# Tokens before memory tokens, memory projections between the GLU chunks, longer and halved tap additions, and queries inside an attention

## The chip, the core and the metric

The kernel runs on one core of a Trainium2 chip. The time is the device time of one execution in microseconds. A core has TensorE (PE, matrix products), VectorE (DVE), ScalarE (ACT), GpSimd (POOL, here mostly an issuer of DMAs) and SyncE (SP, which here only issues loads). Each engine runs its own queue in order; semaphores order the engines against one another.

## What is computed

A two-layer decoder trunk over 1024 tokens of 1024 channels in fp32, with 256 memory tokens:

```python
mem_n = rms_norm(mem, mem_norm_g)
for l in range(2):
    h = rms_norm(x, mix_norm_g[l])
    mk, mv = split(mem_n @ w_mem_kv[l])             # 4 heads x 64 each
    mk = rms_norm(heads(mk), mem_k_norm_g[l])
    if l == 0:
        u = h @ w_in_a                              # 2*768 GLU columns, 256 memory queries
        c = a * sigmoid(gate)                       # Conformer GLU
        c = causal_depthwise_conv(c, width=31)      # 768 channels
        mixed = silu(layer_norm(c))
    else:
        u = h @ w_in_b                              # 512 stick-breaking queries, 256 memory queries
        mixed = stick_breaking_attention(rms_norm(q_sb), sb_k, sb_v)
    mem_out = memory_attention(rms_norm(q_mem), mk, mv)
    x = x + concat(mixed, mem_out) @ w_out
    x = x + hier_moe(rms_norm(x))                   # top-1 group, top-2 experts of 16
    if l == 0:
        sb_k, sb_v = split(rms_norm(x) @ w_kv)
```

## The kernel before

Every matrix product that needs accuracy is made of three: an fp32 operand is split into a high part (fp32r, made by ACT as a copy: `whi`, `hth`) and a low part (the rest, made by DVE: `wlo`, `htl`), and high x high, high x low, low x high are added in PSUM. Weights come in chunks of 2048 columns per partition, in the order of `CHUNKS`; SP loads them into two raw buffers, ACT splits the high part (L605), DVE the low part (L1020). On either engine a chunk's split is placed by hand with `advance(n)`. A raw buffer is loaded again once the low part before it is made, and a split buffer is written again once PE has used the chunk before it (`PREV`, `chunk_done`).

Normalised tiles of tokens go through PE transposes into the banks 0 and 1 of PSUM, alternating over one list of jobs (`JOBS`); ACT copies the high part out, DVE the low part, and a bank is free when both have done so. Tiles of 128 tokens x 256 columns (`TILES`) go to the banks 2 to 5 in turn, a tile waiting for the fourth one before it.

**Layer 0, mixing half.** The order before is: memory tokens are loaded, normalised and transposed; constants; four memory chunks (keys and values for both layers, two tiles each); then the eight token tiles (`nmix0`); then six GLU chunks of 128 channels, each in two halves of 512 tokens (L1782 to L1784; 48 products per half), with the eight tiles of memory queries (`qm`) ahead of the fourth. For each half ACT takes the sigmoid (L852) and DVE multiplies it into `cin` (L1369). The keys of both layers are transposed between the two halves of the first chunk.

The convolution of a channel tile has 31 taps. The first `PE_TAPS[c]` are products with diagonal matrices on PE (`conv_base`, L1760); for the next `ADD_TAPS[c]` ACT makes the products (L826) and POOL issues DMAs that add them up in SBUF (L550), one after the other into the same target, from two product buffers in turn; the rest, `V_TAPS[c]`, are multiply-adds on DVE (L1404) into two sums, which are added to each other (L1416) and to the DMA's sum (L1418). The GLU products, splits and norms that DVE does beside are put in after fixed taps (`glu_at`, `weights_at`, `HM0_AT`, `ATT_AT`). ACT's product of tap k waits until the addition of tap k-2 has landed, and it is in front of ACT's other work in the queue. From a point in channel 4 the memory attention's steps on DVE (`attention_steps`: maxima, outputs, low parts) are put between the taps. After the last GLU half PE does the heads of `hm0`, the scores of the first tile, the base of channel 5, the attention of eight token tiles, and the channel sums of the LayerNorm; `mean_ready` ends that.

**Layer 1, head.** After keys and values PE does eight tiles of memory queries (`qm`), eight of query chunk 0 (`qs`), the heads of `hm1`, eight of chunk 1, the heads of `hq0`, the memory attention, the heads of `hq1`, and then the stick-breaking attention (L1846). A step of the memory attention is: scores of the next tile (L1565), maxima (DVE, L1108), exponentials (ACT, L684), transposes of the weights (L1601), copies (ACT, L645), outputs (L1575), division (DVE, L1117), transposes of the outputs (L1583). The scores alternate between two pairs of banks; the weights have one buffer. `head_norm` (DVE, L1094 to L1099) normalises all eight tiles of a name at once.

Of the kernel before, what the change touches and what calls it, by code (L numbers as in the profile page):

```python
# [37 lines left out]
PE_TAPS = [0, 4, 4, 2, 4, 4]  # L38
ADD_TAPS = [5, 7, 7, 7, 7, 3]
# [4 lines left out]

def _tap(c, share):
    return c, V_TAPS[c][int(share * len(V_TAPS[c]))]


HM0_AT, ATT_AT = _tap(2, 0.78), _tap(4, 0.84)
# [79 lines left out]
JOBS += _nt("nmem", MT, True) + [(("cw",), False)] + _nt("nmix0", TT, True) + [(("mk", 0), False), (("mk", 1), False)]  # L129
JOBS += _hn("hm0") + _attn_jobs(0) + _nt("ffn0", TT, False) + _moe_jobs(0)  # L130
JOBS += _nt("nkv", TT, True) + _hn("hk0") + _hn("hk1")
JOBS += _hn("hm1") + _hn("hq0") + _attn_jobs(1) + _hn("hq1") + _nt("ffn1", TT, False) + _moe_jobs(1)
# [14 lines left out]
TILES += [(("qm", 1, 0, t), False) for t in range(TT)] + [(("qs", 1, c, t), False) for c in range(2) for t in range(TT)]  # L147
# [11 lines left out]
def trunk(nc, a, out):  # L159

    ctx = ExitStack()
    with ctx:
# [74 lines left out]
        C = region("region_c", [("X", [P, TT, D], F32)],  # L237
                   [("qmT0", [P, 2, T], F32), ("pb0", [P, 2, D], F32), ("pt0", [P, 2, D], F32), ("on0", [P, 2, MW], F32),
# [3 lines left out]
        E = region("region_e", [("memb", [P, MT, D], F32), ("mth", [P, KT, MEM], F32R), ("mtl", [P, KT, MEM], F32R),  # L242
                    ("cwr", [CW + 2, CC], F32), ("gr", [8, P], F32), ("mkraw", [P, 2, MT, MW], F32)],
# [8 lines left out]
        C["pb1"] = C["hb2"][:, 0:D].rearrange("p (o n) -> p o n", o=1)  # L252
        C["pt1"] = C["hb2"][:, D:2 * D].rearrange("p (o n) -> p o n", o=1)
# [67 lines left out]
        def halves(name, t, h):  # L321

            tok = slice(t * P, t * P + P)
            if name == "nmem":
                return [(0, 4, E["mth"][:, 4 * h:4 * h + 4, tok], E["mtl"][:, 4 * h:4 * h + 4, tok])]
# [12 lines left out]
        NT_BASE = {"nmem": 0, "nmix0": MT, "ffn0": MT + TT, "nkv": MT + 2 * TT, "ffn1": MT + 3 * TT}  # L338
        SQ_BASE = {"nmem": 0, "nmix0": MT, "ffn0": MT + TT, "nkv": MT + 2 * TT, "ffn1": MT + 3 * TT}
        GB = {"nmem": 1, "nmix0": 2, "ffn0": 3, "ffn1": 4}  # L340
# [4 lines left out]
        HB_BEFORE = {"nmix0": ("nmem", MT - 1, 1), "ffn0": ("hm0", 1, 1), "nkv": ("ffn0", TT - 1, 1),  # L345
# [9 lines left out]
        def score_banks(l, t):  # L355

            return 6 if l == 1 and t % 2 else 2
# [18 lines left out]
        def wait_added(eng, n):  # L376
            for k in range(2):
                if n + 1 - k >= 2:
                    eng.wait_ge(sem(f"tap_added{k}"), 16 * ((n + 1 - k) // 2))
# [27 lines left out]
        def _(sp):  # L407
# [34 lines left out]
            def load_x(src):  # L442
                for t in range(TT):
                    sp.dma_start(X[:, t, :], src[t * P:(t + 1) * P, :]).then_inc(sem(f"x_in{t}"), 16)
# [70 lines left out]
        def _(pool):  # L515
# [68 lines left out]
        def _(act):  # L584
# [45 lines left out]
            def stats(name, source, tiles, ready):  # L630

                for t in range(tiles):
                    ready(t)
                    m = SQ_BASE[name] + t
                    if t == 0 and name in HB_BEFORE:
                        act.wait_ge(xp_ready, JOB[HB_BEFORE[name]] + 1)
                    if m >= 1:
                        act.wait_ge(sem("sq_ready"), m)
                    act.activation(hb[:, 0:D], source(t), ACT.Square, accum_out=ssqx[:, t:t + 1]).then_inc(sem("sq_ready"), 1)
# [11 lines left out]
            def norm_out(name, tiles, next_gain=None):  # L651
                for t in range(tiles):
                    for h in range(2):
                        v = half_view((name, t, h))
                        out_hi((name, t, h), [(hi, v[:, k0:k1, :]) for k0, k1, hi, _ in halves(name, t, h)])
                if next_gain:
                    load_gain(next_gain)

            def tile_copy(key, dst):
                act.wait_ge(pj_ready, TILE[key] + 1)  # L660
                b = 2 + TILE[key] % 4
                act.activation(dst, PS[:, b, 0:WC], ACT.Copy).then_inc(pj_a, 1)
# [9 lines left out]

            def memory_attention(l):
                pb, pt, nb = C[f"pb{l}"], C[f"pt{l}"], 2 - l
                k0 = 6 if l == 0 else 4
                for t in range(TT + 1):
                    if t < TT:
                        act.wait_ge(sem("s_max"), l * TT + t + 1)
                        if t >= nb:
                            act.wait_ge(xp_ready, JOB["p", l, t - nb, 1] + 1)  # L680
                        if (l, t) == (0, 1):
                            act.wait_ge(sem("base_ready"), CT - 1)
                        for h in range(MH):
                            ins = act.activation(pb[:, t % nb, h * MEM:(h + 1) * MEM],  # L684
                                                 banks(score_banks(l, t))[:, h * MEM:(h + 1) * MEM], ACT.Exp,
                                                 bias=nmx[:, t, h:h + 1], accum_out=psm[:, t, h:h + 1])
                        ins.then_inc(sem("p_ready"), 1)
                        for h in range(2):
                            key = ("p", l, t, h)
                            if t >= nb and h == 0:  # L690
                                act.wait_ge(sem("pv_ready"), l * TT + t - nb + 1)
                            out_hi(key, [(pt[:, t % nb, h * 512:(h + 1) * 512], bank(JOB[key] % 2))])
                    if t >= 1:
                        key = ("o", l, t - 1)
                        v = bank(JOB[key] % 2)[:, 0:2 * P].rearrange("p (k t) -> p k t", k=2)
                        tok = slice((t - 1) * P, t * P)
                        dst = B["hth_b"][:, :, tok] if l == 0 else A["hth_a"][:, 4:6, tok]
                        out_hi(key, [(dst, v)])
# [74 lines left out]
            load_gain("nmem")  # L773


# [1127 lines left out]
```

## Time and profile before

| what | us |
| --- | --- |
| median of the runs (1437.55 to 1441.92) | 1438.14 |
| the profiled execution | 1435.99 |
| its span, first to last instruction | 1434.3 |
| busy in the span: PE, DVE, ACT, POOL | 1209.0, 885.0, 625.1, 232.4 |

The profile is one execution. Its rows name an engine, the line of the kernel, the operation, output and inputs, and in brackets how long the engine had been idle and what released it. Matmuls are pipelined, so that the busy time of one (0.28 us) is longer than the distance to the next (0.12 us): durations of a run of products are taken from the distance between two ends. The granted clock is TensorE's, 1.00 being 2.4 GHz.

### The profile page before, as it was taken

How to read it: one execution, taken by the hardware profiler on the slowest of the kernel's cores; microseconds unless marked ns; L12 is line 12 of the kernel's file. 1: busy time of each engine (PE TensorE's matmuls, PEld its weight loads, DVE VectorE, ACT ScalarE, POOL GpSimd, SP SyncE). 2: the span in 40 equal slices, each digit the busy share in tenths (PEclk: the TensorE clock that was granted, in tenths of full speed). 3: DMA queues.
4: the chain of work that ended last, by engine and by line, in shares of the span. 5: the costliest groups of instructions: out<-in, count | busy, mean ns of one | idle time of the engine just before them, and what ended most of it. 6: DMA issues, size and time to landing. Idle time of an engine off the chain costs nothing.

```text
span 1434.3 us, 20567 instructions
## 1 busy us (share of the span) xinstructions
PE 1209.0 (84%) x7857; PEld 1022.0 (71%) x7857; DVE 885.0 (62%) x1566; ACT 625.1 (44%) x1106; POOL 232.4 (16%) x175
## 2 busy tenths in 40 slices
PE   3899997978599947999929999978999993999990
PEld 2776785645299936888818999955878982888870
DVE  3659869959543465777757432343874447577765
ACT  4434223444621234666636323255672142566650
POOL 1001101100000004666400000000000001466320
PEclk9889998989899968999969999999999996999995
DMA  8315634520060137999956201000005132899968
GB/s 296 89 32 120 137 81 103 103 44 1 15 235 16 70 95 275 396 375 368 333 206 234 75 30 44 1 1 0 1 1 191 45 132 90 299 382 379 375 222 351
DMA packets 94937, 223.96 MB, mean 156 GB/s; under 512 B 25174, under 2 KB 56920, under 8 KB 84857
## 3 DMA queue, kind: packets, MB, share of 16 engines
q1 hardware_dynamic: 57312, 158.35, 30.6%
q0 software_dynamic: 22176, 49.32, 12.1%
q10 hardware_dynamic: 15352, 14.98, 3.0%
q8 instruction: 64, 1.05, 0.3%
q14 instruction: 33, 0.26, 0.1%
HBM read 189.04 MB, written 49.28 MB: 166 GB/s over the span
## 4 chain that ended last, share of the span: by engine, by line
PE 70%; DVE 12%; DMA 7%; issue 6%; ACT 5%; ACTq 0%; SPq 0%; DVEq 0%; POOLq 0%
PE PS L1530 8%; PE PS L1531 8%; PE PS L1532 8%; PE PS L1699 6%; PE PS L1687 4%; PE PS L1688 4%; PE PS L1689 4%; PE PS L1668 3%; PE PS L1782 3%; PE PS L1784 3%; PE PS L1783 3%; PE PS L1760 3%; DMA wraw<-in_moe_w_in 2%; PE PS L1507 2%; PE PS L1868 2%
## 5 line engine op out<-in xcount | busy, mean ns | idle before, releaser
L1530 PE MATMUL PS<-whi,hth_a 128*128 128x256 f32 x768 | 220.4, 287 | 15.9 <-DVE htl_a L1437 12.6
L1532 PE MATMUL PS<-whi,htl_a 128*128 128x256 f32 x768 | 218.6, 285 | 0.0
L1531 PE MATMUL PS<-wlo,hth_a 128*128 128x256 f32 x768 | 218.5, 285 | 0.0
L554 POOL DMA_INDIRECT xg<-hn,idx x62 | 64.6, 1042 | 837.7 <-DVE idx L1224 722.0
L1020 DVE TENSOR_TENSOR wlo<-wraw,whi 128x2048 fp32r<-128x2048 f32 (+1 forms) x81 | 182.5, 2256 | 16.6 <-ACT whi L605 16.6
L605 ACT ACTIVATE whi<-wraw 128x2048 fp32r<-128x2048 f32 (+1 forms) x81 | 152.2, 1883 | 89.2 <-PE PS L1532 56.8
L1530 PEld LDWEIGHTS PS<-whi,hth_a 128*128 128x128 f32 x768 | 147.3, 192 | 17.1 <-DVE htl_a L1437 13.5
L1687 PE MATMUL PS<-whi,xth 128*128 128x256 f32 x496 | 146.7, 296 | 2.9 <-ACT xth L645 2.9
L561 POOL DMA_INDIRECT ybuf<-ysb,idx x62 | 136.4, 2200 | 66.4 <-DVE ysb L1251 27.4
L1531 PEld LDWEIGHTS PS<-wlo,hth_a 128*128 128x128 f32 x768 | 146.7, 191 | 0.2 <-issue 0.2
L1532 PEld LDWEIGHTS PS<-whi,htl_a 128*128 128x128 f32 x768 | 146.2, 190 | 0.0
L1688 PE MATMUL PS<-wlo,xth 128*128 128x256 f32 x496 | 141.4, 285 | 0.0
L1689 PE MATMUL PS<-whi,xtl 128*128 128x256 f32 x496 | 140.7, 284 | 0.0
L1051 DVE TENSOR_TENSOR xtl<-PS,xth 128x512 fp32r<-128x512 f32 x124 | 80.1, 686 | 61.1 <-ACT xth L645 60.9
L1687 PEld LDWEIGHTS PS<-whi,xth 128*128 128x128 f32 x496 | 95.0, 191 | 4.2 <-ACT xth L645 3.7
L1668 PEld LDWEIGHTS PS<-ident,xg 128*128 128x128 f32 x496 | 66.0, 193 | 42.1 <-issue 39.5
L1689 PEld LDWEIGHTS PS<-whi,xtl 128*128 128x128 f32 x496 | 95.5, 193 | 0.0
L1688 PEld LDWEIGHTS PS<-wlo,xth 128*128 128x128 f32 x496 | 95.4, 192 | 0.0
L1310 DVE TENSOR_TENSOR X<-X,PS 128x256 f32<-128x256 f32 x64 | 26.9, 420 | 105.5 <-PE PS L1532 99.5
L645 ACT ACTIVATE xth<-PS 128x512 fp32r<-128x512 f32 x124 | 67.5, 603 | 54.8 <-PE PS L1668 54.8
L1507 PE MATMUL PS<-ident,hb 128*128 128x128 f32 x272 | 47.3, 326 | 48.1 <-issue 18.3
L1668 PE MATMUL PS<-ident,xg 128*128 128x128 f32 x496 | 67.7, 280 | 14.5 <-issue 12.4
(271 smaller groups left out, 2608.5 us busy)
## 6 DMA issues: line engine op xcount, KB each, us to landing
wraw<-in_moe_w_in SPq DMA_DIRECT2D x62, 1024.0 KB, 9.0
dn<-in_moe_w_down SPq DMA_DIRECT2D x32, 512.0 KB, 10.0
hb<-in_moe_w_down SPq DMA_DIRECT2D x30, 512.0 KB, 10.4
cv<-hb POOLq DMA_DIRECT2D x28, 512.0 KB, 4.5
X<-in_x SPq DMA_DIRECT2D x16, 512.0 KB, 10.5
hn<-hb ACTq DMA_DIRECT2D x16, 512.0 KB, 2.7
yg<-ybuf SPq DMA_DIRECT2D x8, 1024.0 KB, 11.8
wraw<-in_w_in_a SPq DMA_DIRECT2D x12, 512.0 KB, 5.4
```

The costliest lines, as they stand in the source:

```text
L561: pool.indirect_dma_start(out=ybuf[l], out_offset=bass.IndirectOffsetOnAxis(ap=idx[:, 1, ORDER[i]:ORDER[i] + 1], axis=0), in_=A["ysb"][:, ...
L605: act.activation(whi(m)[:, 0:w], wraw(m)[:, 0:w], ACT.Copy).then_inc(w_hi, 1)
L1020: dve.tensor_tensor(wlo(m)[:, w], wraw(m)[:, w], whi(m)[:, w].bitcast(F32), ALU.subtract).then_inc(w_lo, 1)
L1051: ins = dve.tensor_tensor(dst, src, hi.bitcast(F32), ALU.subtract)
L1530: pe.matmul(o, hi(k)[:, tok], whi(n)[:, ws], start=k == 0, stop=False)
L1531: pe.matmul(o, hi(k)[:, tok], wlo(n)[:, ws], start=False, stop=False)
L1532: ins = pe.matmul(o, lo(k)[:, tok], whi(n)[:, ws], start=False, stop=k == nk - 1)
L1668: ins = pe.transpose(PS[:, b, k * P:(k + 1) * P], A["xg"][:, i % XGB, at_:at_ + KT * (P - 1) + 1:KT], ident[:])
L1687: pe.matmul(o, xh, whi(n)[:, ws], start=k == 0, stop=False)
L1688: pe.matmul(o, xh, wlo(n)[:, ws], start=False, stop=False)
L1689: ins = pe.matmul(o, xl, whi(n)[:, ws], start=False, stop=k == KT - 1)
L1699: ins = pe.matmul(bank(y_bank(s, h)), E["sgm"][:, s % 2, 1, :], dn_buf(s)[:, h * 512:(h + 1) * 512], start=True, stop=True)
```

## The change

Layer 0: tokens are loaded first, four of eight tiles ahead of weight chunk 0; the first GLU half starts when four are normalised, and the other four are transposed between its products. Memory tokens are loaded when the last token tile is scaled, and are normalised between the halves of GLU chunk 0 and chunk 1; the memory chunks go behind GLU chunks 1 and 2, each layer's key job behind the next GLU chunk; their tiles use the banks 6 and 7, with a lag of two. The small loads move from ACT's queue to SP's. PE takes 16 base taps instead of 18, in channels 3 to 5 only; the DMA additions rise from 30 to 41, each as two halves of 512 tokens with semaphores of their own; DVE's taps fall from 132 to 123. The places of everything that DVE does beside the taps are listed in `beside(c, k)`. The attention's steps start after tap 9 of channel 4.

Layer 1: of the 16 query tiles four come ahead of the heads of `hm1`, two around the first scores, ten inside the attention's steps; the query norms run in units of two tiles (`head_unit`); the heads of `hq0` and `hq1` come in the last step; the scores use one pair of banks, as the query tiles use the banks 6 and 7; the gain for the second feed-forward norm is loaded after the attention, as its buffer now holds the attention's transposed weights.

```diff
-PE_TAPS = [0, 4, 4, 2, 4, 4]
-ADD_TAPS = [5, 7, 7, 7, 7, 3]
+PE_TAPS = [0, 0, 0, 4, 4, 8]
+ADD_TAPS = [8, 10, 10, 9, 7, 3]
-CHUNKS = [("mem", l, c) for l in range(2) for c in range(2)]
-GLU_FIRST = 3
-CHUNKS += [("glu", 0, c) for c in range(GLU_FIRST)] + [("qm", 0, 0)] + [("glu", 0, c) for c in range(GLU_FIRST, CT)]
+CHUNKS = [("glu", 0, 0), ("glu", 0, 1), ("mem", 0, 0), ("mem", 0, 1), ("glu", 0, 2), ("mem", 1, 0), ("mem", 1, 1),
+          ("glu", 0, 3), ("qm", 0, 0), ("glu", 0, 4), ("glu", 0, 5)]
+QS_FIRST = [(0, t) for t in range(4)]
+QS_START = [(1, 0), (1, 1)]
+QS_STEPS = [[(1, 2), (1, 3)], [(0, 4), (1, 4)], [(0, 5), (1, 5)], [(0, 6)], [(1, 6)], [(0, 7)], [(1, 7)], []]
+QS_UNITS = {0: [(1, 2), (1, 3)], 1: [(0, 4), (1, 4)], 2: [(0, 5), (1, 5)], 4: [(0, 6), (1, 6)], 6: [(0, 7), (1, 7)]}
         def score_banks(l, t):
-            return 6 if l == 1 and t % 2 else 2
+            return 2
...
+            load_x(a["x"][0], range(4))
+            load_weight(0)
+            load_x(a["x"][0], range(4, TT))
+            load_weight(1)
+            load_small()
+            sp.wait_ge(h_ready, NT_BASE["nmix0"] + TT)
             for t in range(MT):
-                sp.dma_start(E["memb"][:, t, :], a["mem"][0, t * P:(t + 1) * P, :]).then_inc(sem("mem_in"), 16)
-            load_weight(0)
-            load_weight(1)
-            load_x(a["x"][0])
+                sp.dma_start(C["memb"][:, t, :], a["mem"][0, t * P:(t + 1) * P, :]).then_inc(sem("mem_in"), 16)
...
                     pool.wait_ge(sem("tap_ready"), PROD_BEFORE[c] + k + 2)
-                    if k >= 1:
-                        wait_added(pool, i)
-                    pool.dma_start(added(c), product(i), accum_op=ALU.add).then_inc(sem(f"tap_added{i % 2}"), 16)
+                    for h in range(2):
+                        q = slice(h * 512, (h + 1) * 512)
+                        if k >= 1:
+                            wait_added(pool, i, (h,))
+                        pool.dma_start(added(c)[:, q], product(i)[:, q], accum_op=ALU.add).then_inc(sem(f"tap_added{i % 2}{h}"), 16)
```

ACT's order in layer 0, from the first sigmoid on (`gate(s)`: sigmoid of half s; `taps(c, k0, k1)`: products of the DMA taps; `diagonal(c)`: matrices of the base taps):

```diff
+            gate(0)
+            act.wait_ge(sem("mem_in"), 16 * MT)
+            for t in range(MT):
+                square("nmem", t, C["memb"][:, t, :])
+            gate(1)
+            for t in range(MT):
+                norm_out("nmem", t)
+            advance(1)
+            taps(0, 0, 3)
+            gate(2)
+            taps(0, 3, 5)
+            gate(3)
+            advance(2)
+            memory_copies(0, 0)
+            advance(3)
+            memory_copies(0, 1)
+            advance(4)
+            taps(0, 5, CW)
+            gate(4)
+            taps(1, 0, 5)
+            gate(5)
+            keys_out(0)
+            advance(5)
+            taps(1, 5, 6)
+            memory_copies(1, 0)
+            advance(6)
+            memory_copies(1, 1)
+            advance(7)
+            taps(1, 6, CW)
+            gate(6)
+            taps(2, 0, 2)
+            gate(7)
+            keys_out(1)
+            advance(8)
+            diagonal(3)
             load_router(0)
...
+            taps(3, 5, CW)
+            gate(10)
+            taps(4, 0, 3)
+            gate(11)
+            diagonal(5)
+            taps(4, 3, CW)
+            taps(5, 0, CW)
             memory_attention(0)
```

PE's order in layer 0 (`gated(c, h)`: one GLU half, the first with token tiles between its products; `normed`: waits until a tile's high and low parts are out):

```diff
+            for t in range(4):
+                norm_tile("nmix0", t)
+            normed("nmix0", 3)
+            gated(0, 0, range(4, TT))
+            constants()
+            normed("nmix0", TT - 1)
+            gated(0, 1)
+            for t in range(MT):
+                norm_tile("nmem", t)
+            gated(1, 0)
+            gated(1, 1)
+            normed("nmem", MT - 1)
+            memory_products(0, 0)
+            memory_products(0, 1)
+            gated(2, 0)
+            gated(2, 1)
+            key_job(0)
+            memory_products(1, 0)
+            memory_products(1, 1)
+            gated(3, 0)
+            gated(3, 1)
+            key_job(1)
+            tile_out(pe, ("mem", 1, 1, MT - 1))
+            conv_base(3)
+            pe.wait_ge(sem("cin_ready"), 8)
+            project("qm", 0, 0, TT, KT, hth, htl)
+            tile_out(pe, ("qm", 0, 0, TT - 1))
+            gated(4, 0)
+            gated(4, 1)
+            conv_base(4)
             head_jobs("hm0")
+            gated(5, 0)
+            gated(5, 1)
             memory_attention(0, lambda: conv_base(CT - 1))
```

PE's order in the attention of layer 1:

```diff
+            scores(0)
+            query_tile(*QS_START[1])
+            for t in range(TT):
+                if t + 1 < TT:
+                    scores(t + 1)
+                for c, u in QS_STEPS[t][:1]:
+                    query_tile(c, u)
+                weights_job(t)
+                if t >= 1:
+                    out_job(t - 1)
+                for c, u in QS_STEPS[t][1:]:
+                    query_tile(c, u)
+                if t == TT - 1:
+                    head_jobs("hq0")
+                outputs(t)
             head_jobs("hq1")
+            out_job(TT - 1)
```

On DVE the low part of memory tile 0 and 1 come after taps 1 and 2 of channel 0, `key_norm(0)` and `key_norm(1)` after taps 4 and 16 of channel 1, `head_norm("hm0")` after tap 20 of channel 2, and the splits `advance(1)` to `advance(10)` between, each beside a tap from channel 0 to 3.

## Rows read from the trace of the kernel before

**Rows 1.** The page: busy us by engine; the weight split on ACT.
```profile
PE 1209.0 (84%) x7857; PEld 1022.0 (71%) x7857; DVE 885.0 (62%) x1566; ACT 625.1 (44%) x1106; POOL 232.4 (16%) x175
...
L605 ACT ACTIVATE whi<-wraw 128x2048 fp32r<-128x2048 f32 (+1 forms) x81 | 152.2, 1883 | 89.2 <-PE PS L1532 56.8
```

**Rows 2.** Windows: length, then PE, PEld, DVE, ACT, POOL busy, clock, DMA.
```profile
57.81:79.56 21.75, 14.49 (x66) 10.69 (x65) 18.18 (x33) 10.32 (x25) 0.00 (x0) 0.59 0.18 49
79.56:284.00 204.44, 189.79 (x834) 145.47 (x835) 167.91 (x255) 65.93 (x82) 23.49 (x27) 0.96 0.48 101
284.00:367.50 83.50, 65.57 (x296) 40.22 (x294) 58.68 (x76) 37.03 (x99) 2.58 (x3) 0.90 0.12 24
...
936.60:996.10 59.50, 46.99 (x256) 33.37 (x255) 26.39 (x82) 31.19 (x96) 0.00 (x0) 0.91 0.00 1
```

**Rows 3.** The chain that ended last: start, length, what it was.
```profile
1.27 6.32 DMA memb<-in_mem
...
121.20 1.20 DVE cv L1404
...
161.94 7.11 PE PS L1760 x16
...
943.62 2.00 PE PS L1575 x16
...
949.06 2.00 PE PS L1575 x16
...
996.11 1.98 PE PS L1846 x4
```

**Rows 4.** Timeline of PE: start, length, instruction, idle before and releaser.
```profile
79.56 0.76 PE L1782 MATMUL PS<-hth_a,whi 128*128 128x512 f32 x1 [1.58 <-ACT hth_b L645]
...
964.40 0.69 PE L1583 MATMUL PS<-ident,on 128*128 128x128 f32 x2 [5.25 <-DVE on L1117]
```

**Rows 5.** Timeline of ACT, sigmoids, exponentials and a tile's copy.
```profile
115.72 0.60 ACT L852 ACTIVATE sg<-PS 128x512 f32<-128x512 f32 x1 [1.42 <-PE PS L1784]
...
126.96 0.60 ACT L852 ACTIVATE sg<-PS 128x512 f32<-128x512 f32 x1 [5.25 <-PE PS L1784]
...
283.99 0.60 ACT L852 ACTIVATE sg<-PS 128x512 f32<-128x512 f32 x1 [8.55 <-PE PS L1784]
...
300.44 0.47 ACT L684 ACTIVATE pb<-PS,nmx 128x256 f32<-128x256 f32 x1 [4.11 <-DVE nmx L1109]
...
871.25 0.39 ACT L662 ACTIVATE hb<-PS 128x256 f32<-128x256 f32 x1 [2.50 <-PE PS L1532]
```

**Rows 6.** Timeline of DVE.
```profile
11.82 2.48 DVE L1072 SCALAR_TENSOR_TENSOR hb<-memb,rsx,gb 128x1024 f32<-128x1024 f32 x2
...
79.38 0.21 DVE L1353 CUSTOM_DVE_ANT_0 junk<-mkraw 128x64 bf16<-128x64 f32 x1
...
83.32 0.22 DVE L1353 CUSTOM_DVE_ANT_0 junk<-mkraw 128x64 bf16<-128x64 f32 x1
...
105.83 0.76 DVE L1393 TENSOR_SCALAR cv<-cin,cw 128x1024 f32<-128x1024 f32 x1
...
109.94 2.29 DVE L1020 TENSOR_TENSOR wlo<-wraw,whi 128x2048 fp32r<-128x2048 f32 x1 [1.49 <-ACT whi L605]
```

**Rows 7.** DMA from 0 to 30 us in 40 equal slices.
```profile
GB/s 0 0 109 82 371 371 388 372 397 360 298 382 385 370 350 350 374 389 407 415 391 406 365 365 381 371 384 395 380 387 421 399 367 40 59 209 242 350 389 329
```

**Rows 8.** Tap additions: POOL's timeline, their line, DMA from 175 to 196 us.
```profile
136.51 0.86 POOL L550 DMA_DIRECT2D cv<-hb  x1 [4.16 <-issue]
141.60 0.85 POOL L550 DMA_DIRECT2D cv<-hb  x1 [4.24 <-DMA cv<-hb]
...
L550 POOL DMA_DIRECT2D cv<-hb x28: 851/860/1115, 108.4 to 285.9; - x28
...
DMA  0000069997710000699976000006999760000069
...
cv<-hb POOLq DMA_DIRECT2D x4, 512.0 KB, 4.5
```

More of the change, by code:

```diff
@@ L628, in load_router, with square @@
                               ).then_inc(sem("router_in"), 16)
[L630 to L639, printed above, removed]
+            def square(name, t, source):
+                m = SQ_BASE[name] + t
+                if m >= 1:
+                    act.wait_ge(sem("sq_ready"), m)
+                act.activation(banks(6), source, ACT.Square, accum_out=ssqx[:, t:t + 1]).then_inc(sem("sq_ready"), 1)
             def out_hi(key, pairs):
@@ L649, in half_view, with norm_out @@
                 return bank(JOB[key] % 2).rearrange("p (k t) -> p k t", k=4)
[L651 to L657, printed above, removed]
+            def norm_out(name, t):
+                for h in range(2):
+                    v = half_view((name, t, h))
+                    out_hi((name, t, h), [(hi, v[:, k0:k1, :]) for k0, k1, hi, _ in halves(name, t, h)])
             def tile_copy(key, dst):
                 act.wait_ge(pj_ready, TILE[key] + 1)
-                b = 2 + TILE[key] % 4
-                act.activation(dst, PS[:, b, 0:WC], ACT.Copy).then_inc(pj_a, 1)
+                act.activation(dst, tile_bank(TILE[key]), ACT.Copy).then_inc(pj_a, 1)
             def heads_out(name, gain, dst):
@@ new lines, in weights_across, with values_across @@
+            def weights_across(l, t):
+                pt, nb = C[f"pt{l}"], 2 - l
+                for h in range(2):
+                    key = ("p", l, t, h)
+                    if t >= nb and h == 0:
+                        act.wait_ge(sem("pv_ready"), l * TT + t - nb + 1)
+                    out_hi(key, [(pt[:, t % nb, h * 512:(h + 1) * 512], bank(JOB[key] % 2))])
+            def values_across(l, t):
+                key = ("o", l, t)
+                v = bank(JOB[key] % 2)[:, 0:2 * P].rearrange("p (k t) -> p k t", k=2)
+                tok = slice(t * P, (t + 1) * P)
+                dst = B["hth_b"][:, :, tok] if l == 0 else A["hth_a"][:, 4:6, tok]
+                out_hi(key, [(dst, v)])
@@ new lines, in taps @@
+            def taps(c, k0, k1):
+                for k in range(k0, min(k1, ADD_TAPS[c])):
+                    j = PE_TAPS[c] + k
+                    i = ADD_BEFORE[c] + k - 1
+                    if k == 0:
+                        act.wait_ge(sem("cin_ready"), 2 * c + 2)
+                        to = added(c)
+                    else:
+                        wait_added(act, i - 1)
+                        to = product(i)
+                    act.activation(to, E["cin"][:, c % 2, j:j + T], ACT.Copy, scale=cw[:, c, j:j + 1]).then_inc(sem("tap_ready"), 1)
@@ new lines, in _ @@
+            advance(7)
[6 more added lines that the diff above has]
+            diagonal(3)
+            load_router(0)
+            for t in range(TT):
+                tile_copy(("qm", 0, 0, t), raw_heads("hm0")[:, t * WC:(t + 1) * WC])
+                taps(2, t + 2, t + 3)
+            advance(9)
+            taps(3, 0, 3)
+            gate(8)
+            taps(3, 3, 5)
+            gate(9)
@@ L1128, in lows @@
                     out_lo(key, [(lo, v, hi)])
+                if l == 1:
+                    return maxima, outputs, lows
                 steps = [lambda: maxima(0)]
@@ L1584, in out_job, with weights_job @@
                     ins.then_inc(xp_ready, 1)
[L1586 to L1596 removed]
+                def weights_job(t):
                     pe.wait_ge(sem("p_ready"), l * TT + t + 1)
@@ new lines, in gated @@
+                if s >= 2:
+                    pe.wait_ge(sem("cin_ready"), s - 1)
+                at = 0
+                for g in range(2):
+                    o = bank(2 + 2 * (s % 2) + g)
+                    for k in range(KT):
+                        ws = slice(k * WC + g * P, k * WC + (g + 1) * P)
+                        q = slice(h * 512, (h + 1) * 512)
+                        pe.matmul(o, whi(n)[:, ws], hth(k)[:, q], start=k == 0, stop=False)
+                        pe.matmul(o, whi(n)[:, ws], htl(k)[:, q], start=False, stop=False)
+                        ins = pe.matmul(o, wlo(n)[:, ws], hth(k)[:, q], start=False, stop=k == KT - 1)
+                        if k == KT - 1 and g == 1:
+                            ins.then_inc(sem("glu_ready"), 1)
+                        if tiles and k % 4 == 3:
+                            norm_tile("nmix0", tiles[at])
+                            at += 1
```

536 lines of the change are left out of this document (303 added, 233 removed).

## The prediction

> **What bounds the kernel now.** I read the page first: TensorE (PE) is busy 84% of the span [rows 1], but that is an average, so the stages come next, by the table of windows [rows 2]. The change touches two of them. In the mixing half of layer 0 the first GLU product starts at 79.56 us [rows 4], the last GLU half ends at 283.99 [rows 5], and the LayerNorm's mean closes at the end of the next window, 367.5. Between the first two PE is busy 189.8 of 204.4 us at a clock of 0.96; between the last two VectorE (DVE), 58.7 of 83.5, and PE, 65.6, take turns. Before 79.56 VectorE does no convolution at all: its first tap is at 105.83 [rows 6], because memory tokens, their projections and all eight token tiles come first. In the head of layer 1 PE is busy only 47.0 of the 59.5 us from 936.6 on: the memory attention leaves it 12.5 us idle, 5.25 of them in one wait for VectorE [rows 2, 4].
>
> So the price of the start is read from PE's queue, not from VectorE's sum: a tap that starts 40 us earlier gains that only if PE brings the next GLU halves as early.
>
> **Start of layer 0.** Tokens now come first. The load stream runs at about 375 GB/s from 3.0 us (the fifth slice of 0.75 us [rows 7]). Four token tiles and a gain (2.6 MB) then land at about 3.0 + 7.0 and some latency, 10.4. Behind that lie the last square and the inverse root (two squares and the root took 4.2 for the memory tokens, from their landing at 7.59 to the first scaled tile at 11.82 [rows 3, 6]; I take 3), four tiles at 2.72 (eight took 21.75 us [rows 2]) 10.9, and, now on the same queues, one weight split on ScalarE (ACT) 1.88 [rows 1], its low half on DVE 2.29 [rows 6] and squares of later tokens, about 2.5. First GLU product at 31, instead of 79.6: 48.5 us earlier. The 15 small loads move from ACT's queue to SP's, behind the second weight chunk; they are wanted only at about 49. The memory load waits on SP until the last token is scaled (44) and holds up weight chunk 2 until some 53; that chunk is wanted at 67.
>
> **PE from there to the last GLU half.** A GLU half takes 11.25 us (two ends of rows 5, 115.72 and 126.96), a tile of 24 products 2.88 (the copy's 0.38 and its wait of 2.50 [rows 5]), one tap of the PE base 1.78 (four take 7.11 [rows 3]). Before, the 204.4 us were 12 halves 135, 8 query tiles 23, 14 base taps 24.9 (channels 1 to 4: 4+4+2+4), 1 of transposes and about 20.5 of stalls. After: halves 135, query tiles 23, eight memory tiles 8 x 2.88 = 23, 8 base taps 14.2 (channels 3 and 4), four token tiles inside the first half 6, two memory tiles 2, keys 2, constants 1, the heads of hm0 3.3 (an estimate: four turns of four transposes and a copy), and stalls. The stalls I get by walking the four queues against one another with these durations: 2 at the first halves (token norms), 2.5 at the second memory tile (its bank waits for a low part that DVE makes after its second tap), 4 at key_job(0) (behind key_norm, 4 us of DVE [rows 6], in channel 1), 3 at weights of chunks 6 and 7, 4.5 and 4 at conv_base(3) and (4) (diagonals behind ScalarE's queue). They are 20, and the sum is 229.5: last GLU half at 31 + 229.5 = 260.5, against 284.0. So of 48.5 us won at the start 25 go back: the memory products were in the prologue and are now in the stage. **Minus 23.5.**
>
> **DVE and the tap additions.** DVE loses 9 of 132 taps at 1.20 us [rows 3], 11 us, and takes in two key norms (8), four weight lows (9) and four memory lows (2.6) that lay in the prologue: about even, and PE sets the pace, so this is nothing by itself. Without PE as its cover it would cost the 9.
>
> The additions go from 30 to 41, each as two halves of 256 KB. A chain of full ones runs at 5.09 us each, landing in 4.5 [rows 8]; of that the DMA engines move data for about 2.7 (an addition is seven slices of 0.525 us with shares that add up to about 5), the rest is latency. A half thus lands in 1.8 + 1.35 = 3.2, and with the 0.55 from landing to the next issue, the halves beside each other, the pitch is 3.7. The bounds: 2.8 (all of the landing scales) and 5.1 (none does). I take 3.7. It matters through ACT, whose product of tap k waits for addition k-2 and stands in front of gates: at channel 0's end (taps start at 63: 31, two halves with the tiles 30.5, the gate) DVE waits about 6 us (adds of the last three taps, which ACT can only start at 104), in channel 1 about 4.
>
> The Trainium skill ("DMA: Bandwidth & Descriptors", section "Anatomy of one DMA — SWDGE (gpsimd) path") fits a DMA from GpSimd as 2.0 us plus bytes over 436 GB/s: 3.2 for the full one, where the trace has 4.5, and 2.6 for a half, which no row here shows. By its rule halving saves 0.6 and the pitch would be 4.4, an estimate; the time would then be 1415.
>
> **From the last GLU half to the mean.** Before 83.5 us [rows 2]. DVE now has 16 taps of channel 4 and 20 of channel 5 left there, not 6 and 24: +7.2. ACT has seven products left instead of four, each behind an addition at 3.7, so the first exponentials come some 24 us after the last half instead of 16.5 [rows 5]; meanwhile DVE has its taps, up to the second maximum, where it stands as it does now. Four attention steps remain behind the last channel instead of six: -4.5 (of the 83.5 some 11 lie there). Together **+3**.
>
> Layer 0: -23.5 + 3 = **-20.5**, with 3.7 per addition; -27 at 2.8 (key_job(0) no longer waits, seven products end 5 us sooner) and -9 at 5.1 (PE +4.5, the end +7).
>
> **Head of layer 1.** Only PE's 12.5 us of idle can be won. One step of the attention takes 5.44 us from outputs to outputs [rows 3], and PE's idle is mostly elsewhere (12.5 less the one wait of 5.25 leaves 0.9 a step), so a query tile of 2.88 put into it hides only under some 0.7 and is otherwise added. The walk: the third of eight memory-query tiles is copied at 871.25 [rows 5], so the eighth at 885.6; from there four query tiles 11.5, the heads of hm1 2.8, tile, scores and tile 7.6, a wait of 2 for the first exponentials: 909.5. Three steps with two tiles at 10.6: 941.3. Four with one at 8.8: 976.5. Then the last norm unit (about 4) holds the heads of hq0; those, the outputs, hq1's heads and the last low take to 990, against 996.1 [rows 3]. The split norms cost four more inverse roots per name, all beside PE. The scores lose their second bank: scores(t+1) now waits for exponentials(t), but those run beside outputs(t), four of about 0.47 [rows 5] under 2.00 [rows 3]. If that cover is missing, 2 us per step come back, 16 in all. **Minus 6**, bounds -12.5 and +10. The gain of ffn1 and the router loads move later on ACT, the latter beside conv_base(3); the gain is wanted 120 us later.
>
> Sum: -26.5 against the profiled 1435.99 (span 1434.3), which lies 2.1 below the median of the runs shown; **1410**.
>
> **Rivals.**
> 1. Half additions gain nothing, pitch 5.1: -9 and -6 or less in layer 1, 1421 to 1430. For it: the latency part of the 4.5 us is not separated by any row. Against it: the engines are busy for over half of it.
> 2. The clock eats the start: the window in which tile transposes wait for DVE and ACT has a clock of 0.59 [rows 2], and the first GLU half is now cut up by just such tiles. At the lower level, 1.2 GHz, a GLU half takes another 11.25 us; one half gives 1421, two 1432, and a little more leaves nothing: no change. Against it: the window that holds all the GLU halves shows 0.96, though it too begins right behind those transposes.
> 3. The stalls close up: if the queues fit better than my walk, PE's 20 us of waiting go and the last half ends at 240: 1389 to 1395.
> 4. **Slower:** the two halves of an addition do not overlap but queue behind each other. Before, 28 of them went out from 108.4 to 285.9 [rows 8], 27 x 5.09 = 137 us of chain and 40 of pauses. Now 41 start at 72 and may end at 361 to be no later than the present end: (361 - 72 - 40) / 41 = 6.1 us per addition is break-even; 7.0 costs 41 x 0.9 = 37, less 6: 1467; two full landings, 9.1, would give 1553. For it: one queue, and twice the DMAs. Against it: the busy share of the engines leaves room for a second one in flight.
> 5. Layer 1 alone turns out worse by the missing score bank (+10): 1426; a part of cases 1 and 2, no case by itself.
>
> **How the numbers follow.** Forecast 0.56 (1399 to 1420). Rival 1 0.15, all faster. Rival 2 0.14: half of it faster, most of the rest no change. Rival 3 0.07. Rival 4 0.08. A measurement of this kernel tells 0.3%, 4.3 us. Faster 0.56 + 0.15 + 0.07 + 0.06 = 0.84; same 0.06; slower 0.08 + 0.02 = 0.10. The range leaves out rival 4, most of rival 3 and the far end of 2: 1398 to 1432.
>
> **What would show it.** Right: the first GLU product near 31 us, first tap near 63, last GLU half near 260, mean near 347, first logits of layer 1 about 6 us nearer to the start of the qm tiles than now. Wrong: a clock under 0.8 from 31 to 62; additions at over 5 us; DVE idle at the channels' last additions for over 10 us; scores in layer 1 waiting for exponentials with PE idle.

## The result, and the profile after

| | before | after |
|---|---|---|
| time, median (range) | 1440.34 us (1436.59 to 1444.36) | 1432.31 us (1430.77 to 1435.93) |
| profiled execution, time and span | 1435.99, 1434.3 us | 1433.63, 1431.6 us |
| busy TensorE, VectorE, ScalarE, GpSimd | [rows 1] | 1207.5, 888.4, 635.9, 271.6 us |

Both were timed again side by side. The ratio is 0.9952, with a 95% interval of 0.9942 to 0.9961: faster by 8 us. The forecast was 26.5 us less than the profiled execution of the kernel before, that is 1410 us; the time lies 0.3 us above the end of the range. The profiled execution before is 4.4 us under its median here and the one after 1.3 us above its own, so the two spans differ by 2.7 us only.

The start came as forecast. These are lines of the timelines of TensorE, VectorE and ScalarE of the changed kernel (start, length, instruction, idle before it and what ended that idle):

```profile
30.84 0.76 PE L1944 MATMUL PS<-hth_a,whi 128*128 128x512 f32 x1 [1.72 <-issue]
...
61.96 0.75 DVE L1540 TENSOR_SCALAR cv<-cin,cw 128x1024 f32<-128x1024 f32 x1
...
279.02 0.60 ACT L821 ACTIVATE sg<-PS 128x512 f32<-128x512 f32 x1 [1.30 <-PE PS L1946]
...
302.39 0.47 ACT L701 ACTIVATE pb<-PS,nmx 128x256 f32<-128x256 f32 x1
...
995.67 2.29 DVE L1647 TENSOR_TENSOR_SCAN hb<-stay 128x1023 f32<-128x1023 f32 x1 [3.46 <-ACT stay L1033]
```

The first GLU product starts at 30.84 us against 79.56 [rows 4], the first tap at 61.96 against 105.83 [rows 6]. But the last GLU half ends at 279.02 against 283.99 [rows 5], and the exponentials begin at 302.39 against 300.44. Of 48.7 us of lead 5 are left 248 us later, and none at the mean (370.40 against 367.50; the trace of the kernel before without its additions, which is as fast by its median, see below, has the mean at 369.43):

```profile
30.84:279.02 248.18, 218.10 (x1071) 177.46 (x1071) 170.73 (x273) 93.19 (x118) 60.14 (x69) 0.93 0.61 126
279.02:370.40 91.38, 73.78 (x296) 43.16 (x296) 69.29 (x86) 40.55 (x106) 11.39 (x14) 0.91 0.24 43
```

These are windows with the columns of [rows 2]. TensorE is idle for 30.1 of the 248.18 us and its clock is 0.93. It is lower behind the stops: after 8.1 us without a product it is 0.50 (1.2 of 2.4 GHz) from 131.50 to 135.50 us, and after 8.7 us 0.50 from 179.00 to 183.00. The waits show where the lead was lost. Waits of VectorE, from 60 to 375 us (who waits, for whom, us in total, times, longest):

```profile
DVE cv L1559 <- DMA cv<-hb: 34.4, 3, 14.6
DVE junk L1166 <- ACT pt L682: 15.9, 1, 15.9
DVE cin L1459 <- ACT sg L821: 14.3, 4, 5.2
DVE mx L1180 <- PE PS L1741: 13.5, 1, 13.5
```

The first line does not exist before the change. It is the last addition of a channel, and its three times stand in VectorE's timeline at the ends of channels 0, 1 and 3:

```profile
120.73 1.23 DVE L1559 TENSOR_TENSOR cv<-cv 128x1024 f32<-128x1024 f32 x1 [11.14 <-DMA cv<-hb]
...
171.65 1.23 DVE L1559 TENSOR_TENSOR cv<-cv 128x1024 f32<-128x1024 f32 x1 [8.65 <-DMA cv<-hb]
...
276.67 1.23 DVE L1559 TENSOR_TENSOR cv<-cv 128x1024 f32<-128x1024 f32 x1 [14.61 <-DMA cv<-hb]
```

What is queued behind them on VectorE is what TensorE then waits for: key_norm(0) behind the first (key_job(0), L1917), the GLU products of channel 3 behind the second (conv_base(3), L1928) and those of channel 5 behind the third (the first scores, L1741). Its waits from 30 to 375 us begin with:

```profile
PE PS L1928 <- DVE cin L1459: 8.7, 1, 8.7
PE PS L1917 <- DVE mkraw L1453: 8.1, 1, 8.1
PE PS L1741 <- ACT pb L701: 6.6, 5, 3.5
PE PS L1741 <- DVE cin L1459: 4.6, 1, 4.6
PE PS L1944 <- ACT pt L682: 4.3, 1, 4.3
PE PS L1928 <- ACT pb L827: 3.6, 1, 3.6
```

The 4.3 us of L1944 are at the fifth GLU chunk: it waits for ScalarE's copies of the query tiles, and the products of channel 2, which wait for additions, stand between those copies (without additions 0.5 us are left). ScalarE's waits, from 60 us on, begin with the products that wait for additions, in front of gates and copies:

```profile
ACT hb L840 <- DMA cv<-hb: 49.5, 20, 4.2
ACT sg L821 <- PE PS L1946: 31.8, 8, 7.0
ACT hb L840 <- issue: 23.0, 7, 5.6
```

In the chain that ended last the additions now have 9%, ahead of every single line; before, one addition of 4.56 us stands in it:

```profile
DMA cv<-hb 9%; PE PS L1706 7%; PE PS L1708 7%; PE PS L1707 7%; PE PS L1877 6%; PE PS L1865 4%; PE PS L1866 4%; PE PS L1867 4%; PE PS L1846 3%; DMA wraw<-in_moe_w_in 2%; PE PS L2088 2%; PE PS L1683 2%; DMA yg<-ybuf 1%; PE PS L1741 1%; PE PS L1799 1%
```

Layer 1 did what was forecast: from the mean to the first stick-breaking scan there are 625.3 us (995.67 - 370.4), against 631.9 before (999.4 - 367.5): 6.6 less.

### The profile page after: what moved, and what is told of

It is laid out like the page before. It is cut to its first block, busy times and chain, and to the rows that moved or that the text cites. A ratio compares the mean times of both kernels' runs of the same rounds, so it can differ in the third digit from the quotient of the medians.

```text
span 1431.6 us, 20866 instructions
## 1 busy us (share of the span) xinstructions
PE 1207.5 (84%) x7849; PEld 1023.3 (71%) x7849; DVE 888.4 (62%) x1680; ACT 635.9 (44%) x1115; POOL 271.6 (19%) x227
## 4 chain that ended last, share of the span: by engine, by line
PE 57%; DMA 14%; issue 12%; DVE 11%; ACT 5%; SPq 0%; POOL 0%; DVEq 0%; POOLq 0%; ACTq 0%
DMA cv<-hb 9%; PE PS L1706 7%; PE PS L1708 7%; PE PS L1707 7%; PE PS L1877 6%; PE PS L1865 4%; PE PS L1866 4%; PE PS L1867 4%; PE PS L1846 3%; DMA wraw<-in_moe_w_in 2%; PE PS L2088 2%; PE PS L1683 2%; DMA yg<-ybuf 1%; PE PS L1741 1%; PE PS L1799 1%
## 5 line engine op out<-in xcount | busy, mean ns | idle before, releaser
L1706 PE MATMUL PS<-whi,hth_a 128*128 128x256 f32 x768 | 225.4, 294 | 15.9 <-DVE htl_a L1578 12.6
L590 POOL DMA_INDIRECT ybuf<-ysb,idx x62 | 130.1, 2099 | 67.6 <-DVE ysb L1325 27.4
L579 POOL DMA_DIRECT2D cv<-hb x78 | 68.1, 920 | 222.0 <-ACT hb L840 137.2
L1683 PE MATMUL PS<-ident,hb 128*128 128x128 f32 x272 | 43.7, 310 | 47.7 <-issue 18.4
```

The source lines that it names most:

```text
L590: pool.indirect_dma_start(out=ybuf[l], out_offset=bass.IndirectOffsetOnAxis(ap=idx[:, 1, ORDER[i]:ORDER[i] + 1], axis=0), in_=A["ysb"][:, ...
L1706: pe.matmul(o, hi(k)[:, tok], whi(n)[:, ws], start=k == 0, stop=False)
```

## The experiments

**Is it the additions? Without them, after and before.** In both kernels GpSimd issues none, so that the convolution lacks these taps, and the waits for them become waits for the products (places of the edit in the changed kernel, cut):

```diff
-                        pool.dma_start(added(c)[:, q], product(i)[:, q], accum_op=ALU.add)...
...
-                        wait_added(act, i - 1)
+                        act.wait_ge(sem("tap_ready"), PROD_BEFORE[c] + k - 1)
...
-                wait_added(dve, ADD_BEFORE[c] + ADD_TAPS[c] - 1)
+                dve.wait_ge(sem("tap_ready"), PROD_BEFORE[c] + ADD_TAPS[c])
```

The changed kernel: 

> All tap additions are left out (the products of all taps are still made by ScalarE, in the same places; only the first product of each channel enters the sum, so the convolution misses the others). Theory A (the chain of additions eats the start): the waits of 11.1, 8.7 and 14.6 us at the ends of channels 0, 1 and 3 go, the waits of TensorE at key_job(0) and conv_base(3) shrink from 8.1 and 8.7 to under 4, the last GLU half moves from 279 to about 260 us, and the time falls by 17 to 27 us, to 1405 to 1415. Theory B (TensorE's own order, with the memory products in the stage, sets the pace and the additions are hidden): the last half stays at 274 to 280 and the time within 1426 to 1433.

The kernel before: 

> The kernel before with all its additions left out in the same way as in the changed kernel (products made, only the first of each channel enters the sum). In its trace VectorE never waits for an addition and ScalarE waits 12.6 us in all. If the additions were hidden there, as my prediction took them to be: 0 to 6 us faster than before, 1433 to 1440; then the order without additions is worth 1440 - 1402.5 = some 35 us and the additions take 30 back. If they cost as much there as in the changed kernel: 1410 to 1420.

Measured: 1402.49 us for the changed kernel, ratio to before 0.9739 (0.9723 to 0.9755), and 1439.88 for the kernel before, 0.9998 (0.9984 to 1.0012). So 30 additions cost nothing where they stood, and 41 cost 29.8 us in the new order, a little more than the 17 to 27 expected. Without them the last GLU half stands at 258.32, where 260.5 was forecast, and the mean at 339.9. The windows from the first product to the last half, and from there to the mean:

```profile
31.00:258.32 227.32, 213.28 (x1071) 173.12 (x1070) 174.46 (x277) 91.03 (x118) 0.00 (x0) 0.97 0.21 59
258.32:339.90 81.58, 70.34 (x296) 41.79 (x296) 65.54 (x81) 39.93 (x106) 0.00 (x0) 0.94 0.01 4
```

TensorE idles 14.0 us instead of 30.1, and the same 1071 matmuls take 213.3 instead of 218.1 us at a clock of 0.97 instead of 0.93. That TensorE's order sets the pace (theory B) is out.

**The size of an addition.** Whole ones in the changed kernel, then quarters (their edit is shown, cut), then halves in the kernel before:

```diff
-                    for h in range(2):
-                        q = slice(h * 512, (h + 1) * 512)
+                    for h in range(4):
+                        q = slice(h * 256, (h + 1) * 256)
...
```

> The 41 additions as whole ones of 512 KB again, all else as in the changed kernel. Theory A: the pitch goes from 3.9 to about 5.1, so each end of a channel that waits today waits another 1.2 us for each of its last three to five additions, and the seven products ahead of the exponentials end 8 us later: 1444 to 1460. Theory B: nothing that counts, 1430 to 1436. Rival C (halving gains nothing, since the two halves share the queue): also 1430 to 1436, but with a pitch in the trace of 4 us or less.

> Each addition of the changed kernel as four of 128 KB instead of two of 256 KB, all else the same. Landings so far: 4.5 us for 512 KB, 3.6 for 256 KB, so 0.9 per 256 KB and 2.7 that does not shrink. If that line holds, a quarter lands in 3.15; but GpSimd's queue needs 0.86 us for each issue, so that four come out over 3.4 us and the last lands later than half additions do: pitch 4.5 or more, time 1434 to 1450. If the landing shrinks in proportion to the bytes and the issues hide: pitch 3.3, 1424 to 1430.

> The kernel before with each of its 30 additions as two of 256 KB, nothing else changed. If they were hidden: within 4 us of before, 1434 to 1441. If not: 5 to 15 us faster (halving is worth 14 us in the changed kernel).

Measured: 1446.67 whole (1.0043, 1.0029 to 1.0058), 1432.45 in quarters (0.9956, 0.9936 to 0.9975), and 1447.62 for the kernel before with halves (1.0054, 1.0036 to 1.0073). GpSimd's timelines of a stretch without pauses, in halves (the changed kernel) and whole:

```profile
193.53 1.75 POOL L579 DMA_DIRECT2D cv<-hb  x2 [22.35 <-ACT hb L840]
197.42 0.86 POOL L579 DMA_DIRECT2D cv<-hb  x1 [2.14 <-DMA cv<-hb]
198.91 0.86 POOL L579 DMA_DIRECT2D cv<-hb  x1 [0.63 <-DMA cv<-hb]
201.27 0.86 POOL L579 DMA_DIRECT2D cv<-hb  x1 [1.50 <-issue]
```

```profile
195.69 0.86 POOL L577 DMA_DIRECT2D cv<-hb  x1 [25.20 <-ACT hb L838]
200.75 0.86 POOL L577 DMA_DIRECT2D cv<-hb  x1 [4.21 <-DMA cv<-hb]
205.75 0.86 POOL L577 DMA_DIRECT2D cv<-hb  x1 [4.14 <-issue]
```

The pitch, from one addition's first issue to the next one's, is 3.9 (193.53, 197.42, 201.27) and 5.0. The landings, as the answers about the additions' line list them, are for halves, for whole ones and for quarters:

```profile
DMA to landing us min/median/max: 3.3/3.6/8.7
```

```profile
DMA to landing us min/median/max: 4.5/4.5/7.3
```

```profile
DMA to landing us min/median/max: 2.7/3.5/8.7
```

So halving is worth 14.4 us here, and quartering nothing more: the median landing falls by 0.1, while GpSimd issues four times, twelve issues in a row taking 10.72 us. My expectation for quarters (1434 or more) was 1.5 us too high at its lower end, and its pitch of 4.5 was wrong: three additions go out between 193.72 and 204.80 us, 3.7 each. In the kernel before, halves were expected to change nothing and cost 7 us. In its one trace the mean is 5.1 us later (372.64 against 367.5), of which 1.9 are also in the trace without additions, and the first expert's activation 10.3 later (564.59 against 554.29), with the first gather landing later; VectorE waits for no addition there. Why is open; nothing further was tried.

**By which way do the additions reach TensorE? The channel ends.** VectorE adds the sum of channels 0 to 3 not at the channel's end but behind tap 6 (channel 4: 2) of the next one, from another buffer; the GLU products wait for the last product only (cut):

```diff
         def added(c):
+            if c == 3:
+                return C["pb0"][:, 1, :]
-            return E["cv"][:, c + 1, :] if c + 1 < CT else ...
+            return E["cv"][:, min(c + 2, CT - 1), :] if c + 1 < CT else ...
...
+                if c >= 2 and h == 0:
+                    dve.wait_ge(sem("tap_ready"), PROD_BEFORE[c - 1])
...
                     beside(c, k)
+                    if 1 <= c <= 4 and k == (2 if c == 4 else 6):
+                        last_add(c - 1)
```

> VectorE adds the sum of the additions of channels 0 to 3 not at the channel's end but some taps into the next channel (the sum lies in another buffer); ScalarE's queue and the additions stay as they are. Theory A with VectorE's channel ends as the way in which the chain reaches TensorE: the three waits of 34 us in all shrink to under 15, key_job(0) waits under 3 us instead of 8.1, conv_base(3) under 5 instead of 8.7, and the time falls by 8 to 18 us, to 1414 to 1424. Theory D (the chain acts through ScalarE, whose products wait for additions ahead of gates and copies): VectorE's waits move to the GLU products, and the time stays within 1427 to 1433.

Measured: 1421.68, ratio 0.9877 (0.9861 to 0.9894), 10.6 us faster than the changed kernel. The waits at key_job(0) and for the GLU products at conv_base(3) are gone; what TensorE waits for now is mostly ScalarE, by its list of waits from 30 to 375 us:

```profile
PE PS L1752 <- ACT pb L703: 12.6, 5, 8.1
PE PS L1939 <- ACT pb L830: 8.3, 2, 4.7
PE PS L1717 <- DVE wlo L1095: 5.6, 1, 5.6
```

That is the exponentials behind seven products, the diagonals (4.7 and 3.6, forecast at 4.5 and 4), and low weights, at 134.74 us those of the fourth memory projection, chunk 6 (3 was forecast). The first and the third are a matter of additions, as theory D had it: without any, TensorE waits 4.3 us for exponentials and not for these low weights. The diagonals are not, they take as long without additions:

```profile
PE PS L1918 <- ACT pb L817: 8.3, 2, 4.7
```

VectorE's waits for sigmoids rose, as theory D said too (28.3 us instead of 14.3; 24.9 without additions), yet the time fell as theory A had it.

**Fewer additions.** Six taps go from the chain to VectorE:

```diff
-ADD_TAPS = [8, 10, 10, 9, 7, 3]
+ADD_TAPS = [6, 8, 10, 7, 7, 3]
```

> The changed kernel with two added taps less in channels 0, 1 and 3, the three at whose ends VectorE waits; VectorE takes these six taps. Theory A: each of the three ends is released two pitches (7.8 us) earlier and VectorE is busy 2.4 us longer, so its waits of 34 us shrink to about 18 and 4 to 12 us reach the end: 1420 to 1428. Rival (ScalarE's queue, whose products wait just as long ahead of gates and copies, is what counts, not the number of additions): 1430 to 1436, with 7 us more of taps on VectorE.

Measured: 1419.29, 0.9858 (0.984 to 0.9876), 13.0 us faster than the changed kernel, a little more than expected. ScalarE makes six products less here, so this run does not part the channel ends from ScalarE's queue. VectorE's wait for additions is down to 3.0 us:

```profile
DVE cv L1559 <- DMA cv<-hb: 3.0, 1, 3.0
```

**ScalarE's order.** Three kernels on top of the deferred sums. The first puts the exponentials ahead of the last five products:

```diff
-            taps(4, 3, CW)
-            taps(5, 0, CW)
-            memory_attention(0)
+            taps(4, 3, 5)
+            memory_attention(0, lambda t: taps(4, t + 5, t + 6) if t < 2 else taps(5, t - 2, t - 1))
...
```

> On top of the kernel with the deferred sums (1421.7): ScalarE starts the exponentials of the memory attention before the last five products of channels 4 and 5, which then lie between its steps. Theory D (products that wait for additions stand in front of other work of ScalarE): VectorE's wait of 17 us for the second scores falls to under 6, the exponentials start at about 282 instead of 292, and the time falls by 6 to 13 us to 1408 to 1416. Rival: the end is set by VectorE's taps and by the products' additions in any order, so the wait comes back at the ends of channels 4 and 5: 1418 to 1424.

Measured: 1413.3, 0.9813 (0.9788 to 0.9839), another 8.4 us. The exponentials start at 281.07 us instead of 291.97, and VectorE's wait for the second scores is 6.76 us instead of 16.96, where under 6 was expected. These are its lines in this kernel, in the changed kernel and in the kernel before:

```profile
288.99 1.22 DVE L1183 TENSOR_REDUCE mx<-PS 128x4 f32<-128x1024 f32 x1 [6.76 <-PE PS L1752]
```

```profile
307.88 1.23 DVE L1180 TENSOR_REDUCE mx<-PS 128x4 f32<-128x1024 f32 x1 [13.52 <-PE PS L1741]
```

```profile
308.60 1.23 DVE L1108 TENSOR_REDUCE mx<-PS 128x4 f32<-128x1024 f32 x1 [7.01 <-PE PS L1565]
```

The second moves diagonals, weights and products in front of the tail (cut), and the third has both orders:

```diff
             gate(6)
-            taps(2, 0, 2)
+            diagonal(3)
+            taps(2, 0, 1)
+            advance(8, 0)
+            taps(2, 1, 2)
             gate(7)
             keys_out(1)
-            advance(8)
-            diagonal(3)
...
+                k = {0: 2, 1: 3, 3: 4, 4: 5, 5: 6, 7: 7}.get(t, CW)
-                taps(2, t + 2, t + 3)
+                taps(2, k, k + 1)
...
```

> On top of the kernel with the deferred sums (1421.7): ScalarE builds the diagonals of channels 3 and 4 earlier, splits the weights of the query tiles earlier, lets the products of channel 2 wait less between the copies of the query tiles, and makes two of channel 3's products before the heads of hm0. Theory D: TensorE's waits at the diagonals (4.7 and 3.6), the low weights (5.6) and the fifth GLU chunk (4.2) go, the last GLU half moves from 268.6 to 255 to 260, and of these 8 to 13 us 3 to 10 reach the end: 1412 to 1419. Rival (VectorE's taps set the pace once its channel ends do not wait): the last half moves, the time does not, 1420 to 1424.

> The orders of both of the kernels above together with the deferred sums. Theory D: the gains add up, 1400 to 1411, beside 1402.5 for the kernel without any additions. Rival: 1416 to 1424.

Measured: 1429.52 (0.9926, 0.99 to 0.9953) and 1418.44 (0.9856, 0.9828 to 0.9884): 8 and 5 us slower than without the new order, a miss for both theories in the first; the second lies in the rival's range, but for another reason. VectorE's waits of the first name the cause:

```profile
DVE wlo L1099 <- ACT whi L636: 33.6, 3, 31.4
```

With advance(8) I had also moved the split of chunk 9 behind the eight query tiles, while VectorE's queue still asked for it ahead of its taps; TensorE then waited 12.60 us for channel 4's GLU products. Put back:

```diff
             keys_out(1)
+            advance(8)
             load_router(0)
```

> The last kernel (deferred sums, both orders) with the split of the next GLU chunk's weights back in front of the query tiles; in the two kernels with the new order VectorE waited 31.4 us for it, in front of its taps. If that wait was what cost them 8 and 5 us: 1397 to 1408, last GLU half at 250 to 260. If VectorE's taps set the pace (rival): 1411 to 1418.

Measured: 1399.26, ratio 0.9715 (0.9695 to 0.9735): 19.2 us faster than the kernel before it, and about as fast as the changed kernel without any additions (1402.49). All 41 additions are in it, as halves. Its windows:

```profile
31.00:258.40 227.40, 211.91 (x1071) 173.78 (x1070) 174.47 (x277) 92.77 (x117) 61.37 (x70) 0.97 0.68 139
258.40:339.90 81.50, 71.38 (x296) 42.98 (x296) 65.53 (x81) 39.90 (x106) 10.77 (x12) 0.92 0.24 43
```

GpSimd's 70 and 12 issues are there, but the last half (258.40) and the mean (339.9) stand where they stand without one. So it was not the traffic of the additions that took most of the 30 us, but who waited for them. That they cost nothing at all in this order is not shown: it was not run without them, and its waits are others than those without additions (5.4 us at the bases of the convolution instead of 8.3, and 5.5 at low weights where there were none). One part of the expectation for the second kernel was wrong: the 5.6 us at the low weights are not at the query tiles, and 5.5 of them are still there.

**Layer 1.** All 16 query tiles ahead of the attention again:

```diff
-QS_FIRST = [(0, t) for t in range(4)]
-QS_START = [(1, 0), (1, 1)]
+QS_FIRST = [(0, t) for t in range(TT)]
+QS_START = [(1, t) for t in range(TT)]
+QS_STEPS = [[] for t in range(TT)]
...
```

> Layer 1 with all 16 query tiles ahead of the memory attention, as in the kernel before, but with the norms in pairs of tiles and the one score bank pair of the changed kernel; layer 0 unchanged. If the gain of layer 1 (6.7 us between the traces) comes from query tiles that fill TensorE's gaps: 5 to 12 us slower, 1437 to 1444, with TensorE idle 10 us or more in the attention. If it comes from the split norms: 1431 to 1434.

Measured: 1439.13, 0.9989 (0.9978 to 0.9999): 6.8 us slower than the changed kernel. The mean is 1.0 earlier (369.4), the first scan 6.4 later (1002.11). TensorE waits 6.8 us for exponentials there (874 to 1003 us) instead of 2.0. So the interleaved queries are worth about 7 us. The split norms and the single pair of score banks, which this run keeps, make little together: 632.7 us from the mean to the first scan, against 631.9 before.

## Why the prediction was wrong

- **Start of layer 0: right.** 31 us was forecast for the first product, 30.84 measured; 63 for the first tap, 61.96 measured. A step within agrees as well: landing and root were put at 13.4, and the first tile is scaled from 13.47. Rival 2 fell: the clock from 31 to 62 us is 1.00.
- **PE's work to the last half: near, in part by luck.** Without additions the last half is 2.2 us from the forecast, where two misses offset each other: the busy time was put at 209.5 (229.5 less 20 of stalls) and is 213.3 there, and the stalls are 14.0.
- **The stalls of 20 us: this step failed.** They are 30.1 us. Three terms were mis-sized: key_job(0) waited 8.1 instead of 4, conv_base(3) 8.7 instead of 4.5, and the fifth GLU chunk 4.3, which stood at nothing, while the 3 at the weights of chunks 6 and 7 did not show (with the deferred sums, where key_job(0) does not wait, they are 5.6). The reason given for conv_base(3), its diagonals, was not what held it here: it was the GLU product behind the end of channel 1. I walked the queues with DVE waits of "about 6" at channel 0's end, "about 4" in channel 1 and none at channel 3's. They were 11.14, 8.65 and 14.61: the first made key_job(0) late, the second conv_base(3). So the prediction's own sign of being wrong came ("DVE idle at the channels' last additions for over 10 us"). Besides, the same matmuls are busy 4.8 us longer than without additions, at 0.93 instead of 0.97, with the level of 1.2 GHz behind the stops. Ten us more of stalls and 8.6 more of busy time make the 18.5 us that the last half came late.
- **From the last half to the mean: +3 forecast, +7.9 measured** (91.38 against 83.50 [rows 2]). The exponentials were put at 24 us behind the last half and came after 23.4. But VectorE has its taps "up to the second maximum" only as far as its list of steps lets it: it stood 13.52 us there, with taps of channels 4 and 5 undone, and not "as it does now" (7.01). Putting the exponentials first gave 8.4 us back. The wait at channel 3's end, which the walk left out, falls here too: four of its products stand on ScalarE behind the heads of hm0, which wait for TensorE, and it ended 2.4 us before the last half's sigmoid, so it cannot have made conv_base(3) late. Between the last half and the mean VectorE is busy 69.29 us, against 65.54 without additions. The two misses, 18.5 and 4.9, are the 23.4 between the forecast of layer 0 (-20.5) and what it did (+2.9 at the mean).
- **The pitch of an addition: near.** 3.7 was taken, 3.9 measured, though a half lands in 3.6 and not in 3.2; the 0.55 up to the next issue is some 0.3. The Trainium skill ("DMA: Bandwidth & Descriptors", section "Anatomy of one DMA — SWDGE (gpsimd) path") fits a DMA from GpSimd as 2.0 us plus bytes over 436 GB/s, by which a half would land in 2.6 us, an estimate. The traces do not agree: 3.6 for a half and 4.5 for a whole one, so that halving saves 0.9 and not 0.6. (The pitch that the prediction worked out by it, 4.4, is rather 4.5 from the 5.09 of [rows 8].) Rival 1 fell by its mechanism, since whole additions cost 14.4 us, though the time lies close to its 1430; rival 4 fell with its break-even of 6.1.
- **What a pitch is worth was too low.** The text had 18 us between pitches of 2.8 and 5.1, 8 per us. Measured are 14.4 for the 1.1 us between half and whole, 13 per us.
- **"DVE ... about even, and PE sets the pace, so this is nothing by itself": wrong for the waits.** Its terms add up to some 9 us more, not to even. That VectorE's taps are covered was true, as far as the time without additions shows; that its waits are covered was not, since TensorE's next work hangs on what is queued behind them.
- **Layer 1: right**, -6 forecast, -6.6 between the traces, 6.8 by the run that puts the queries ahead again.

So the gain of the new order was there, and the price of the additions in the queues was not seen. Without them the change gains 38 us (1440.4 to 1402.5); the additions took 30 of these back. The last kernel reaches that time with all of them, by other orders on ScalarE and VectorE.

## What to carry to other kernels

A transfer that is hidden in one order need not be hidden in another: price it by what is queued behind each instruction that waits for it, on each in-order queue, and not by its own length. Where one long chain of small transfers feeds an engine, let the consumer take its result some instructions later, behind other work, and make its inputs in the gaps of the queue, not ahead of gates that another engine waits for. When an instruction is moved in one engine's queue, look up where the other engines' queues wait for each thing that it did, its look-ahead included.

## What was not expected of the hardware

An addition's landing shrinks from 4.5 to 3.6 us with half the bytes, two in a row, and hardly further with a quarter, four in a row (3.5). Single ones land much later than the median: in the changed kernel 8.69 us for the one issued at 232.34, by the chain of waits between 225 and 300 us:

```profile
232.34 8.69 DMA cv<-hb
```

And halving hidden additions made the kernel before 7 us slower; in its one trace part of that comes far behind the last of them, at the first gather of the experts. Why stays open.
